# Which partition holds which token of an expert: consecutive tokens dealt over both halves of the 128 partitions

**Profiler page.** How to read it: one execution, slowest core, us unless ns; L and a number is a source line. 1 busy time by engine, 2 the same in 40 slices (tenths; PEclk the granted TensorE clock), 3 DMA queues, 4 the chain that set the end, 5 groups by cost and what they waited for, 6 DMA issues and landing times.

```text
span 2265.1 us, 29193 instructions
## 1 busy us (share of the span) xinstructions
PE 1855.6 (82%) x9688; PEld 1296.7 (57%) x9688; DVE 891.6 (39%) x2009; ACT 734.0 (32%) x1873; POOL 735.5 (32%) x812
## 2 busy tenths in 40 slices
PE   2999999889979877878774699999987788788880
PEld 2544445774447766656663355486476667566660
DVE  4677743772334422322231411274442223322233
ACT  3333301651144333333331211142453333333331
POOL 3333300551235533333332600001355334333332
PEclk9799999999989989999897699999999889988895
DMA  9556465212067877777663322101477677777743
GB/s 340 203 206 223 156 232 198 85 38 70 19 267 248 266 232 227 251 232 232 205 188 67 135 79 84 47 1 61 154 272 248 217 223 244 231 230 233 234 111 109
DMA packets 164975, 401.94 MB, mean 177 GB/s; under 512 B 35749, under 2 KB 43285, under 8 KB 164885
## 3 DMA queue, kind: packets, MB, share of 16 engines
q1 hardware_dynamic: 126868, 329.37, 41.0%
q0 software_dynamic: 38016, 71.42, 13.4%
HBM read 390.03 MB, written 77.65 MB: 206 GB/s over the span
## 4 chain that ended last, share of the span: by engine, by line
PE 38%; DMA 37%; issue 9%; POOL 7%; DVE 7%; ACT 2%; POOLq 1%; SPq 0%; DVEq 0%; ACTq 0%
DMA expert_sum<-arena,idx 34%; PE psum L557 5%; PE psum L688 5%; PE psum L543 5%; PE psum L871 3%; PE psum L885 2%; PE psum L912 2%; DVE arena L1344 2%; PE psum L781 2%; DMA arena<-h_rows,idx 2%; PE psum L982 2%; PE psum L951 2%; PE psum L929 2%; POOL expert_sum L2066 1%; PE psum L658 1%
## 5 line engine op out<-in xcount | busy, mean ns | idle before, releaser
L1211 ACT ACTIVATE arena<-psum,lncol 128x128 f32<-128x128 f32 x1024 | 371.6, 468 | 657.2 <-PE psum L759 636.7
L781 PE MATMUL psum<-arena 128*128 128x128 f32 x4096 | 548.2, 294 | 0.0
L781 PEld LDWEIGHTS psum<-arena 128*128 128x128 f32 x4096 | 527.2, 209 | 1.0 <-issue 1.0
L759 PE MATMUL psum<-ident,arena 128*128 128x128 f32 x1024 | 163.8, 312 | 198.0 <-DMA arena<-h_rows,idx 197.9
L1715 DVE COPY arena<-arena 128x1 f32 (+1 forms) x128 | 19.7, 154 | 749.2 <-PE psum L781 722.6
L759 PEld LDWEIGHTS psum<-ident,arena 128*128 128x128 f32 x1024 | 132.3, 159 | 289.9 <-issue 199.8
L2037 POOL TENSOR_TENSOR passed<-ones 128x1 f32<-128x1 f32 x256 | 54.1, 211 | 605.3 <-DMA expert_sum<-arena,idx 561.5
L793 PE MATMUL psum<-arena 128*128 128x512 f32 x512 | 241.1, 593 | 0.3 <-DVE arena L1733 0.3
L2066 POOL DMA_INDIRECT expert_sum<-arena,idx x128 | 207.8, 1623 | 53.1 <-issue 49.7
L1733 DVE SCALAR_TENSOR_TENSOR arena<-psum,arena 128x512 f32<-128x512 f32 x256 | 182.1, 744 | 14.6 <-PE psum L793 13.9
L543 PE MATMUL psum<-arena 128*128 128x512 f32 x384 | 181.2, 635 | 0.0
(11 more groups left out here) (256 smaller groups left out, 2240.7 us busy)
## 6 DMA issues: line engine op xcount, KB each, us to landing
arena<-in_moe_w_dram SPq DMA_DIRECT2D x384, 512.0 KB
arena<-in_ada_w_dram SPq DMA_DIRECT2D x32, 1024.0 KB, 5.3
arena<-in_ssm_w_in_dram SPq DMA_DIRECT2D x10, 2048.0 KB, 10.3
arena<-in_ada_w_dram SPq DMA_DIRECT2D x8, 2048.0 KB, 10.7
arena<-in_ssm_w_out_dram SPq DMA_DIRECT2D x4, 2048.0 KB, 9.5
arena<-in_kv_ada_w_dram SPq DMA_DIRECT2D x4, 1024.0 KB, 5.5
arena<-in_kv_ada_w_dram SPq DMA_DIRECT2D x2, 2048.0 KB, 10.6
expert_sum<-arena SPq DMA_DIRECT2D x2, 2048.0 KB, 9.7
```

The source lines that it names most:

```text
L759: mm = pe.transpose(psum[:, b, P * j:P * j + P], xg[u % 4][:, P * k:P * k + P], ident[:, :])
L781: mm = pe.matmul(psum[:, b, 0:P], w[:, k, :], xeT[u % 2][:, k, :], start=(k == 0), stop=(k == KC - 1))
L1211: ins = act.activation(xeT[u % 2][:, k, :], psum[:, b, P * j:P * j + P], ACT.Identity, scale=h_scale(l, k), bias=h_shift(l, k))
```

**Starting point.**

| | us |
|---|---|
| time, median of 3 runs (lowest to highest) | 2277.95 (2266.78 to 2280.27) |
| time of the profiled execution | 2266.93 |
| span of the profiled execution | 2265.1 |
| TensorE matmul busy | 1855.6 (82%) |
| GpSimd busy | 735.5 (32%) |
| scatter-adds: first issue in layer 0, last issue in layer 1 | 688.8, 2224.9 |

**Reference program.**

```python
def moe_ffn(h, w_router, router_bias, w1, w3, w2, ws1, ws3, ws2):
    ...
    _, eidx = lax.top_k(jnp.where(emask, sel, -jnp.inf), TOP_K)
    wsel = jnp.take_along_axis(scores, eidx, axis=1)
    wsel = wsel / jnp.sum(wsel, axis=-1, keepdims=True) * ROUTED_SCALE
    gate = jnp.einsum('tk,tke->te', wsel, jax.nn.one_hot(eidx, N_EXPERTS, dtype=F32)).astype(h.dtype)
    out = (jax.nn.silu(t @ ws1) * (t @ ws3)) @ ws2
    for e0 in range(0, N_EXPERTS, EXPERT_BLOCK):
        sl = slice(e0, e0 + EXPERT_BLOCK)
        a = jax.nn.silu(jnp.einsum('td,edf->tef', t, w1[sl])) * jnp.einsum('td,edf->tef', t, w3[sl])
        out = out + jnp.einsum('tef,efd->td', a * gate[:, sl, None], w2[sl])
    return out.reshape(bsz, L, dm)
```

**Change tried.**

`slot_no` held 0, 1, 2, ... along its 128 columns, so that partition j took place j. Now column 64a + 32b + 4c + d (a, b of 2, c of 8, d of 4) holds place a + 64b + 2c + 16d. Places 0 to 63 so lie on partitions 0 to 31 and 64 to 95, even places in the lower half and odd ones in the upper; places 64 to 127 lie on the other partitions. The plain numbers 0 to 63, which the ranking of loads needs, get a tile of their own, `expert_no`. `CONSTS` counts two more fills of constants.

```diff
@@ -173,6 +173,7 @@
         before_b = sb("before_b", [P, P], BF16)
         ones_b = sb("ones_b", [P, P], BF16)
         slot_no = sb("slot_no", [P, P], BF16)
+        expert_no = sb("expert_no", [P, E], BF16)
         low8 = sb("low8", [P, EG, EG])
         cols = sb("cols", [P, 3, P])
         bcs = sb("bcs", [P, 240])
@@ -425,7 +426,7 @@
         def h_shift(l, k):
             return lncol[:, l, SH2, k:k + 1]
 
-        CONSTS = 10
+        CONSTS = 12
         ROWS = 7 * 16
         SMALL = 7 * 16
         TILES = [slice(P * t, P * t + P) for t in range(T)]
@@ -1649,7 +1650,7 @@
                 step(dve.scalar_tensor_tensor(pos[:, :, :].rearrange("p a b -> p (a b)"),
                                               mask[:, :, :].rearrange("p a b -> p (a b)"), -4096.0, ps[:, 0:T * E],
                                               ALU.mult, ALU.add))
-                dve.scalar_tensor_tensor(load_keys, ps[:, E * T:E * T + E], float(P), slot_no[:, 0:E], ALU.mult, ALU.add
+                dve.scalar_tensor_tensor(load_keys, ps[:, E * T:E * T + E], float(P), expert_no[:, :], ALU.mult, ALU.add
                                          ).then_inc(drained[MARK[("places", l)][0]], 1)
                 settle()
                 step(dve.tensor_scalar(pos[:, :, :], pos[:, :, :], 4096.0, None, ALU.add))
@@ -1920,7 +1921,11 @@
             step(pool.memset(low8[:, :, :], 1.0))
             pool.memset(ones[:, :], 1.0).then_inc(consts, 1)
             pool.memset(ones_b[:, :], 1.0).then_inc(consts, 1)
-            pool.iota(slot_no[:, :], [[1, P]], base=0, channel_multiplier=0,
+            by_place = slot_no.rearrange("q (a b c d) -> q a b c d", a=2, b=2, c=8)
+            for half in range(2):
+                pool.iota(by_place[:, half, :, :, :], [[P // 2, 2], [2, 8], [16, 4]], base=half, channel_multiplier=0,
+                          allow_small_or_imprecise_dtypes=True).then_inc(consts, 1)
+            pool.iota(expert_no[:, :], [[1, E]], base=0, channel_multiplier=0,
                       allow_small_or_imprecise_dtypes=True).then_inc(consts, 1)
             pool.iota(V[:, :, :, 0], [[0, T], [0, E]], base=0, channel_multiplier=1,
                       allow_small_or_imprecise_dtypes=True).then_inc(consts, 1)
```

**After the run.** The kernel now needs 8.5% less time.

The changed kernel takes 2102.82 us (median of 4 runs, 2072.06 to 2120.31), the kernel before beside it 2272.36 us: ratio 0.9151 (95% interval 0.9063 to 0.924). Every ratio leaves out runs more than 1.5% above the fastest of the same kernel, here 2120.31 us (the profiled one, span 2118.5) and 2119.4, so that 2086.23 and 2072.06 stay (2079.15 in the mean), and a ratio need not be the quotient of the medians given with it. Timed again on another occasion the changed kernel took 2099.89 us against 2282.22, ratio 0.919 (0.9144 to 0.9235); the profile of that occasion has a span of 2100.7 us.

What follows compares the result with a forecast made beforehand. The prediction took the chain of scatter-adds into the one total as the bound, TensorE's matmuls as the floor. It took 1.2 us for each of some 118 experts, 140 us, from 2278: 2138 us, range 2085 to 2245.

Steps and rivals of the forecast that it cites:

- The bound was the chain of scatters: In the two expert loops, each scatter-add into the one total waits for the one before; GpSimd stood 561.5 us in that wait.
- A partition goes with a fixed engine, and the lower half has only half of them: Assumed for the scatters: a partition's rows use a fixed DMA engine, so the change gives twice the engines per scatter.
- The landing of 4.5 us: In the expert loops, a scatter would land 4.5 us after issue, halfway between median 5.9 and best 3.2.
- The difference of 1.4 us: On the chain of scatters in the expert loops, each landing would come 1.4 us sooner.
- The sum, 1.2 us for each of some 118 experts, 140 us: Over both expert loops, 1.2 us saved for each of some 118 experts: 140 us, from 2278 to 2138 us.
- the matmuls' 7.1 to 7.4 us: TensorE's matmul time per expert in the loops, taken as the floor; the shortened chain would come to about 7.6 us.
- The way to the other side: Memory and weight loads set the scatter's landing, and strided token rows make it 0.2 us longer: 2303 us; slower 0.05.

**Why the prediction was right in kind and too small in size.**

**The main cause.** Each scatter-add into the one total waits until the one before has landed, and with an expert's rows on the lower partitions only eight rows moved at a time, half as many as there are DMA engines. With the new places sixteen do: the last scatter, 58 rows with no other load beside it, went from 5.94 to 4.41 us, GpSimd's wait for scatters from 561.5 to 405.5 us, and the span from 2265.1 to 2118.5 us.

**The bound was the chain of scatters: right.** With two totals per token instead of one, and nothing else changed, the kernel took 2073.1 us (ratio 0.9063) with the rows still on the lower half. The engines that carry the rows were therefore not the limit at 8.9 to 9.2 us per expert. The gathers go to the same partitions and could have gained by themselves (TensorE's wait for them fell from 197.9 to 110.0 us), but they were not the bound either: with two totals and the old places TensorE's two waits for gathered rows were 6.3 and 8.8 us in all.

**A partition goes with a fixed engine, and the lower half has only half of them: borne out, though no trace shows the engines singly.** The new order kept within the lower half gave a ratio of 0.9897; both halves, but only partitions 0 to 15, 32 to 47, 64 to 79 and 96 to 111, gave 1.0073; both halves in plain order 0.9348; the change 0.9151. In flight in the last scatter were eight rows at a time before and in the first two of these, fifteen or sixteen in the others. The Trainium skill gives a rule that fits ("DMA: Bandwidth & Descriptors", section "The descriptor swizzle"): engine 8 x (p >> 6) + ((p >> 2) & 7) for partition p of a full transfer. As an estimate by that page, the tokens of each expert were counted from the reference's router, placed, and the rows on the fullest engine averaged over the 128 experts: 7.9 before, 7.6 with the lower half strided, 8.0 with half of the groups, 5.6 with both halves plain, 4.5 with the change. The five times stand in that order. The same skill says that partitions 0 to 63 reach only 8 of the 16 ports of the on-chip memory ("SBUF — State Buffer", section "Door 1: The DMA port swizzle"). No run here used all engines through half of the ports or the reverse, so which of the two sets the pace stays open.

**The landing of 4.5 us, put halfway between the median of 5.9 and the best of 3.2: right only for a scatter with no load beside it.** There 5.66 and 5.94 us became 4.19 and 4.41. Inside the loops the changed kernel's scatters land 7.4 and 6.5 us after issue in the median, and the 5.9 was no time of the loops either: on the chain of waits a scatter took 8.5 and 8.4 us there before, 6.5 to 7.3 after. The difference of 1.4 us held better than the 4.5, with 1.5 us alone and 1.2 to 1.9 in the loops, and as it came from a halfway point, that is partly luck. It could have been had with more reason: eight rows on an engine at 0.44 us of packet time make 3.5 of the 5.94 us, and twice the engines save half of that.

**The sum, 1.2 us for each of some 118 experts, 140 us: this is the step that failed.** Of the 1.4 us per expert, 0.2 were held back for the matmuls' 7.1 to 7.4 us just below the chain and for the weight loads, and ten of the 128 experts were left out without a reason. The medians fell by 170 us on the first occasion and by 182 on the second, and the 2079.15 us that the first ratio of 0.9151 rests on (the mean of 2086.23 and 2072.06) lie 193 us below the kernel before. The count was too small: all 128 experts gained, those at the end of the loops too, where the last two scatters began 6.46 us apart before and 4.98 after; that is worth 12 us. The size was too small as well: from 8.67 and 8.78 us between scatters the loops came to 7.60 and 7.41 in one profile and to 7.36 and 7.49 in the other, 1.22 and 1.30 us less in the mean, and 193 us over 128 experts would be 1.5 us, an estimate. What the last 0.2 us of it are stays open, as the runs of 2086.23 and 2072.06 us have no profile. The matmuls were no fixed floor to hold anything back for: in the windows of the loops they took 7.1 and 7.4 us per expert at a mean granted clock of 0.92 and 0.90 of 2.4 GHz, and 6.8 and 6.5 us at 0.96 and 0.98 after the change, where TensorE waited less. The time of one matmul goes with the clock: 149 ns in the mean at 0.92, 142 at 0.96, 139 at 0.98 and, with two totals and the new places, 134 at 1.00, so time times clock stays at 134 to 137 ns.

**The way to the other side, memory and weight loads setting the landing and the strided order making it worse: fell.** The strided order in the lower half made the kernel 1% faster, not slower, and the same rows beside the same loads took less time once they lay on both halves. The 1% is what one fewer row on the fullest engine of some experts might give; it was not separated from the order.

**An explanation that was too narrow: that the new places act through the serial chain alone.** With two totals, where scatters no longer wait for each other, they still brought 2073.1 us down to 1962.35 (from a ratio of 0.9063 to 0.8592). With the rows on the lower half and two totals, the weight loads set the pace, and TensorE's two waits for weights were 68.3 and 32.2 us; with the rows on both, it waited for none. In the kernel with one total no such wait is in the trace, before or after, so there the shorter chain is the cause that the runs show.

**What to carry to other kernels.**

When an indirect DMA fills fewer than 128 partitions, spread the rows so that every DMA engine gets the same few; of the orders that ran here, the best dealt one row to each group of four partitions, the lower and the upper half in turn, then round again. Read its cost in a place where it runs alone, as rows on the fullest engine times the packet time of a row, plus a constant (here 8 x 0.44 + 2.5 = 6.0 us before and 4 x 0.47 + 2.5 = 4.4 after); beside other loads it was 2 to 3 us more. If serial DMAs set the period, ask also what the engines will be short of once they don't: here taking the chain apart and spreading the rows paid one after the other, 0.906 and then 0.859.

**What the hardware showed unexpectedly.**

- A scatter-add's time hangs on the rows that one engine gets, not on the rows in all: 58 rows took 5.9 to 6.1 us with eight in flight and 4.4 to 4.8 with fifteen or sixteen, at 0.44 to 0.48 us of packet time for a row of 4 KB. Which engine holds which partition is inferred from the orders of places that were tried.
- Where GpSimd's rows lie can hold up SyncE's weight loads, which move none of them: with two totals and all rows on the lower half, the median issue of a weight load took 1.37 us, and 0.38 with the rows on both, though the mean DMA share in the first loop's window was only 0.84 with the rows on the lower half. That full engines do it is argued from the places, not seen.
- A floor taken from busy matmul time moves: the matmuls took 7.1 us per expert at a mean granted clock of 0.92, where TensorE stood idle for a fifth of the window, and 6.45 us at 1.00, where it ran without a gap.
